# Hybrid mixer of a two-layer decoder trunk: a prologue of one token tile, norm weights applied at the turned output, layer norm as two VectorE passes

### What is the reference?

```python
def hybrid_mixer(x, cos, sin, w_in, b_igate, b_fgate, mlstm_norm, q_norm, kv_norm, w_uq, w_ukv, w_out):
    h = x @ w_in                              # q, k, v, o (512 each), gates 4+4, c_q 256, c_kv 128, k_r 64
    q_m, k_m, v_m, o_m, i_pre, f_pre, c_q, c_kv, k_r = jnp.split(h, offs, axis=-1)
    hm = mlstm_chunkwise(q, k * 128**-0.5, v, i_pre + b_igate, f_pre + b_fgate)   # 4 heads of 128
    hm = rms_norm(hm.transpose(0, 2, 1, 3), mlstm_norm.reshape(4, 128))
    y_m = (hm * jax.nn.sigmoid(o_m)).reshape(B, S, 512)
    q = rms_norm(c_q, q_norm) @ w_uq          # rope on 64 of 192 columns of each head
    kv = rms_norm(c_kv, kv_norm) @ w_ukv
    y_a = causal_attention_blocked(qh, kh, v)
    return jnp.concatenate([y_m, y_a], axis=-1) @ w_out

x = layer_norm(DEEPNORM_ALPHA * x + y, ln_mix_g[layer], ln_mix_b[layer])
```

### What does the change do?

The prologue handles the first tile alone; the second tile's items stand in rounds 0 to 3, places 1 and 11 to 19. VectorE's weight setup (`dve_mixer_setup`) moves from ahead of the prologue into it, behind the item G2. All eight input blocks get a buffer of their own, and the table of the first tile is stored and loaded ahead of blocks 4 to 7. The heads' norm weights, which were multiplied into the first half of `w_out` (staged in float32), are multiplied in when Y is emptied; all of `w_out` comes by one casting DMA. The mixer's layer norm was: ScalarE (x * rstd - mean * rstd), GpSimd times g, VectorE plus b; it is now VectorE (x - mean) * g, then VectorE (times rstd) + b, with GpSimd computing rstd from two small operations and not three. The weight casts for the MLPs move two rounds later, the cast of a coming tile's input one round earlier, its DMA transposes from place 0 of the tile's last round to place 10 of the round before.

```diff
 def prologue():
-    order = [("B", j, h) for j in range(4) for h in range(2)]
-    order += [("G", 0), ("G", 1), ("G", 2), ("G", 3)]
-    order += [("B", j, h) for j in range(4, 8) for h in range(2)]
-    order += [("T", 0, 0), ("T", 0, 1), ("G", 4), ("G", 5), ("C", 0), ("G", 6), ("G", 7)]
-    order += [("Q", 0, m) for m in range(8)]
-    order += [("T", 1, 0), ("T", 1, 1), ("R", 0), ("C", 1), ("R", 1), ("D", 0)]
-    order += [("Q", 1, m) for m in range(4)] + [("D", 1)] + [("Q", 1, m) for m in range(4, 8)]
-    return order + feat(0) + feat(4) + [("V", 0), ("X", 0), ("O", 0)]
+    order = [("B", j, h) for j in range(4) for h in range(2)]
+    order += [("G", 0), ("G", 1), F(0), ("G", 2), F(1), ("G", 3), F(2), F(3), F(4), ("C", 0), ("T", 0, 0), ("T", 0, 1)]
+    order += [F(5), ("R", 0), F(6), ("D", 0), F(7)]
+    return order + [("Q", 0, m) for m in range(8)] + [("V", 0), ("X", 0), ("O", 0)]
...
-        if t == 1:
-            at[13] += [(("F", 1, 2 * r), "A")]
-            at[17] += [(("F", 1, 2 * r + 1), "A")]
+        if i == 0:
+            for n in range(8):
+                at[11 + n] += [(("B", 4 + n // 2, n % 2), "AD"[n % 2])]
+        elif i == 1:
+            at[1] += [(("G", 4), "A")]
+            at[13] += [(("G", 5), "A")]
+            at[15] += [(("G", 6), "A")]
+            at[17] += [(("F", 1, 0), "A")]
+            at[19] += [(("F", 1, 1), "A")]
+        elif i == 2:
+            at[1] += [(("G", 7), "A")]
+            at[13] += [(("C", 1), "D")]
+            at[14] += [(("T", 1, 0), "D")]
+            at[15] += [(("T", 1, 1), "D")]
+            at[16] += [(("F", 1, 2), "A")]
+            at[17] += [(("F", 1, 3), "A")]
+            at[18] += [(("R", 1), "D")]
+            at[19] += [(("F", 1, 4), "A")]
+        elif i == 3:
+            at[1] += [(("F", 1, 5), "A")]
+            at[13] += [(("F", 1, 6), "A")]
+            at[14] += [(("Q", 1, 0), "A"), (("Q", 1, 4), "D")]
+            at[15] += [(("F", 1, 7), "A")]
+            at[16] += [(("Q", 1, 1), "A"), (("Q", 1, 5), "D")]
+            at[17] += [(("Q", 1, 2), "A"), (("Q", 1, 6), "D")]
+            at[18] += [(("Q", 1, 3), "A"), (("Q", 1, 7), "D")]
+            at[19] += [(("D", 1), "A")]
...
 # dve_round
-            e.tensor_copy(M.yo[:].rearrange("p c t -> p (c t)"), b[:, :].bitcast(BF16)).then_inc(s("outD"), 1)
+            tp = b[:, :].bitcast(BF16)
+            g = M.gmn[:].unsqueeze(2).broadcast_to((128, 4, 128))
+            e.tensor_tensor(M.yo[:, 0:4, :], tp[:, 0:512].rearrange("p (c t) -> p c t", c=4), g, op=ALU.mult).then_inc(s("yg"), 1)
+            e.wait_ge(s("yg"), key[1] + 1)
+            e.tensor_copy(M.yo[:, 4:8, :].rearrange("p c t -> p (c t)"), tp[:, 512:1024]).then_inc(s("outD"), 1)
...
-        if i < 0 and p == 8:
+        if i < 0 and p == P.place["G", 0][1]:
             dve_angles(e, s, M, 1)
+        if i < 0 and p == P.place["G", 2][1] + 1:
+            dve_mixer_setup(e, s, C, M, io)
...
             e.bn_aggr(st[:, 12:14], st[:, 0:12]).then_inc(s("lbn"), 1)
+            e.wait_ge(s("lbn"), 3 * b + 3)
+            e.scalar_tensor_tensor(x[:], x[:], st[:, 12:13], M.gb[:, 0, :], op0=ALU.subtract, op1=ALU.mult).then_inc(s("lg"), 1)
...
-        if i >= 1 and p == 18:
+        if i >= 1 and p == 17:
             e.wait_ge(s("lg"), b + 1)
-            e.tensor_tensor(x[:], x[:], M.gb[:, 1, :], op=ALU.add).then_inc(s("lb"), 1)
+            e.wait_ge(s("lrs"), 2 * (b + 1))
+            e.scalar_tensor_tensor(x[:], x[:], M.st[b % 2][:, 14:15], M.gb[:, 1, :], op0=ALU.mult, op1=ALU.add).then_inc(s("lb"), 1)
...
 # act_round
-        if i >= 1 and p == 15:
-            e.activation(x[:], x[:], AF.Identity, bias=M.st[b % 2][:, 15:16], scale=M.st[b % 2][:, 14:15]).then_inc(s("lnm"), 1)
...
 # pool_round
-            e.tensor_scalar(st[:, 15:16], st[:, 12:13], st[:, 14:15], -1.0, op0=ALU.mult, op1=ALU.mult).then_inc(s("lrs"), 1)
-            e.tensor_tensor(x[:], x[:], M.gb[:, 0, :], op=ALU.mult).then_inc(s("lg"), 1)
...
-        if p == 3 and 4 <= i <= 11:
-            c = i - 4
+        if p == 3 and 6 <= i <= 13:
+            c = i - 6
...
-        if p == 7 and i >= 0 and r == 1 and t + 1 < NST:
+        if p == 7 and i >= 0 and r == 0 and t + 1 < NST:
...
 # sp_round
-        if i >= 0 and p == 0 and r == 3 and t + 1 < NST:
+        if i >= 0 and p == 10 and r == 2 and t + 1 < NST:
             sp_mixer_input(e, s, M, io, k)
```

More of the change, by code:

```diff
@@ L81, in prologue, with F @@
 def prologue():
-    def feat(f0):
-        return [("F", 0, f) for f in range(f0, f0 + 4)]
+    def F(f):
+        return ("F", 0, f)
     order = [("B", j, h) for j in range(4) for h in range(2)]
-    order += [("G", 0), ("G", 1), ("G", 2), ("G", 3)]
-    order += [("B", j, h) for j in range(4, 8) for h in range(2)]
-    order += [("T", 0, 0), ("T", 0, 1), ("G", 4), ("G", 5), ("C", 0), ("G", 6), ("G", 7)]
-    order += [("Q", 0, m) for m in range(8)]
-    order += [("T", 1, 0), ("T", 1, 1), ("R", 0), ("C", 1), ("R", 1), ("D", 0)]
-    order += [("Q", 1, m) for m in range(4)] + [("D", 1)] + [("Q", 1, m) for m in range(4, 8)]
-    return order + feat(0) + feat(4) + [("V", 0), ("X", 0), ("O", 0)]
+    order += [("G", 0), ("G", 1), F(0), ("G", 2), F(1), ("G", 3), F(2), F(3), F(4), ("C", 0), ("T", 0, 0), ("T", 0, 1)]
+    order += [F(5), ("R", 0), F(6), ("D", 0), F(7)]
+    return order + [("Q", 0, m) for m in range(8)] + [("V", 0), ("X", 0), ("O", 0)]
 def item_plan():
@@ L227, in mixer_buffers @@
     M.ql.append(A.alloc("ql", [128, 4, 512], BF16))
-    M.qr = [A.alloc("qr", [128, 4, 512], BF16) for _ in range(2)]
+    M.qr = [A.alloc("qr", [128, 4, 512], BF16)]
+    off_qr = A.off
+    M.qr.append(A.alloc("qr", [128, 4, 512], BF16))
     M.tab = [A.alloc("tab", [128, 512], F32) for _ in range(2)]
@@ L276, in mixer_buffers @@
     M.Cbf = A.alloc("Cbf", [128, 4, 130], BF16)
+    spare = A.alloc("xs", [128, D], F32)
     end = A.off
@@ L282, in mixer_buffers @@
     M.krs = A.alloc("krs", [128, 8, 64], F32)
-    off = A.off
     M.xs = [A.alloc("xs", [128, D], F32) for _ in range(4)]
-    A.off = off
-    M.wos = A.alloc("wos", [128, 4, D], F32)
     assert A.off <= end
@@ L293, in mixer_buffers @@
     M.sn = [A.alloc("sn", [128, 512], F32) for _ in range(4)]
+    A.off = off_qr
+    M.xs += [A.alloc("xs", [128, D], F32), spare, M.gb[:, 0, :], M.gb[:, 1, :]]
     A.off = off_ql
@@ L332, in pool_mixer_setup @@
     w_out_v = io["w_out"].rearrange("(c p) n -> p c n", p=128)
-    e.dma_start(out=M.wout[:, 4:8, :], in_=w_out_v[:, 4:8, :]).then_inc(s("w_out"), 16)
+    e.dma_start(out=M.wout[:], in_=w_out_v).then_inc(s("w_out"), 16)
 def sp_mixer_setup(e, s, C, M, io):
@@ L344, in positions, with table @@
             e.dma_start(out=M.posi[32 * q:32 * q + 32, :], in_=src.partition_broadcast(32)).then_inc(s("posi"), 16)
+    def table(half):
+        for k in range(2):
+            e.wait_ge(s("sine"), 2 * half + k + 1)
+            e.dma_start(out=io["tab"][k, :, half * 512:(half + 1) * 512], in_=M.sn[2 * half + k][:]).then_inc(s("tabst"), 16)
+        e.wait_ge(s("tabst"), 32 * (half + 1))
+        sp_table(e, s, M, io, half)
     def block(j):
-        if j >= 4:
-            wait_full(e, s, M, ("B", j - 4, 1))
-        e.dma_start(out=M.xs[j % 4][:], in_=io["x"][j * 128:(j + 1) * 128, :]).then_inc(s("xs%d" % (j % 4)), 16)
+        e.dma_start(out=M.xs[j][:], in_=io["x"][j * 128:(j + 1) * 128, :]).then_inc(s("xs%d" % (j % 4)), 16)
     e.dma_start(out=M.frq[:], in_=io["rope_freq"]).then_inc(s("frq"), 16)
@@ L361, in sp_mixer_setup @@
     positions(1)
+    table(0)
     for j in range(4, 8):
         block(j)
[L364 to L373, removed]
+    table(1)
 STAGED = 7 * 16
@@ L497, in dve_absorb @@
         e.tensor_copy(M.wq[:, :, h * 128:(h + 1) * 128], src).then_inc(s("wabs"), 1)
[L500 to L503, removed]
 def pe_round(e, s, C, M, i):
@@ L581, in item @@
             for c in range(4):
-                op = e.transpose(b[:, c * 128:(c + 1) * 128], M.xs[j % 4][:, (4 * h + c) * 128:(4 * h + c + 1) * 128], M.idf[:])
+                op = e.transpose(b[:, c * 128:(c + 1) * 128], M.xs[j][:, (4 * h + c) * 128:(4 * h + c + 1) * 128], M.idf[:])
         elif kind == "T":
@@ L657, in item @@
                 if k == 0:
-                    e.wait_ge(s("wabs"), 8)
                     e.wait_ge(s("w_out"), 16)
@@ L779, in act_round @@
             e.activation(M.og[j % 2][:], M.og[j % 2][:], AF.Exp, scale=-1.0).then_inc(s("og"), 1)
-        if i >= 1 and p == 15:
-            b = i - 1
-            x = M.xr[b % 2]
-            e.wait_ge(s("lrs"), 3 * (b + 1))
-            e.activation(x[:], x[:], AF.Identity, bias=M.st[b % 2][:, 15:16], scale=M.st[b % 2][:, 14:15]).then_inc(s("lnm"), 1)
 def evac_feature(e, s, M, key, copy):
@@ L796, in evac_feature, with dve_round @@
     return copy(dst[:, f % 4, :])
-def dve_round(e, s, C, M, i):
+def dve_round(e, s, C, M, io, i):
     ps = C.ps
@@ L895, in dve_round @@
             empty(key)
```

(44 more changed lines are left out.)

### What does the profiler show before the change?

How to read it: one execution, slowest core, us unless ns; L and a number is a source line. 1 busy time by engine, 2 the same in 40 slices (tenths; PEclk the granted TensorE clock), 3 DMA queues, 4 the chain that set the end, 5 groups by cost and what they waited for, 6 DMA issues and landing times.

```text
span 3110.1 us, 55103 instructions; the slowest of 8 cores (3077.2 to 3110.1 us)
## 1 busy us (share of the span) xinstructions
PE 2804.0 (90%) x15672; PEld 1387.0 (45%) x15672; DVE 1964.0 (63%) x3368; ACT 1483.5 (48%) x3019; POOL 1244.7 (40%) x1514
## 2 busy tenths in 40 slices
PE   2878588899999939999999999999999999999995
PEld 1434244455555514444444444444444444444442
DVE  3444254444444337687878787878787777777774
ACT  1334255555566615455545555545554444444442
POOL 1244244434333333244544444445453333333334
PEclk9988799999999969999999999999999999999998
DMA  9247877685642155334433333375343333333323
GB/s 179 62 86 119 75 124 114 111 111 99 120 80 54 52 149 148 72 96 95 106 94 98 102 95 92 101 205 146 95 112 103 99 85 105 99 92 99 99 77 117
DMA packets 267843, 323.85 MB, mean 104 GB/s; under 512 B 106592, under 2 KB 227680, under 8 KB 265824
## 3 DMA queue, kind: packets, MB, share of 16 engines
q1 hardware_dynamic: 250400, 256.62, 30.6%
q0 software_dynamic: 17152, 63.72, 14.7%
HBM read 276.00 MB, written 109.05 MB: 124 GB/s over the span
## 4 chain that ended last, share of the span: by engine, by line
PE 75%; DVE 9%; issue 5%; DMA 3%; POOL 3%; SPq 2%; ACT 2%; DVEq 0%; POOLq 0%; ACTq 0%
PE psb L1287 34%; PE psb L1304 17%; PE psb L575 4%; PE psb L662 4%; PE psb L546 3%; PE psb L531 3%; PE psb L532 3%; PE psb L565 2%; DVE u L1436 1%; DVE xr L1452 1%; SPq L391 1%; DMA krs<-w_in 1%; DVE u L1438 1%; POOL xr L1070 1%; PE psb L1337 1%
## 5 line engine op out<-in xcount | busy, mean ns | idle before, releaser
L1287 PE MATMUL psb<-xT,wup 128*128 128x512 bf16 x5632 | 1330.0, 380 | 49.1 <-DMA wup<-wup_bf 41.6
L1376 ACT ACTIVATE u<-psb,cw 128x512 f32<-128x512 f32 x704 | 546.2, 776 | 890.1 <-PE psb L1287 885.9
L1287 PEld LDWEIGHTS psb<-xT,wup 128*128 128x128 bf16 x5632 | 547.0, 98 | 688.7 <-issue 55.8
L1527 POOL TENSOR_TENSOR hT<-u 128x512 bf16<-128x512 f32 x352 | 448.2, 1273 | 917.7 <-ACT u L1404 914.7
L1304 PE MATMUL psb<-wdn,hT 128*128 128x512 bf16 x2816 | 718.4, 379 | 19.7 <-DVE xr L1452 18.6
L1436 DVE SCALAR_TENSOR_TENSOR u<-psb,cw,u 128x511 f32<-128x511 f32 x704 | 524.2, 745 | 318.6 <-ACT halo L1377 317.6
L1438 DVE SCALAR_TENSOR_TENSOR u<-psb,cw,u 128x510 f32<-128x510 f32 x704 | 526.9, 748 | 76.4 <-DVE u L1436 3.2
L1304 PEld LDWEIGHTS psb<-wdn,hT 128*128 128x128 bf16 x2816 | 273.8, 98 | 357.6 <-issue 31.3
L752 ACT ACTIVATE PT<-psb 128x512 bf16<-128x512 f32 x528 | 302.1, 595 | 259.7 <-PE psb L532 253.2
L1404 ACT ACTIVATE u<-u 128x512 f32<-128x512 f32 x352 | 221.2, 629 | 86.5 <-DVE u L1444 86.3
L546 PE MATMUL psb<-vck,PT 128*128 128x129 bf16 x2112 | 192.4, 222 | 71.6 <-DVE yO L893 50.0
(11 more groups left out here) (225 smaller groups left out, 2800.8 us busy)
## 6 DMA issues: line engine op xcount, KB each, us to landing
wdn<-wdn_bf SPq DMA_DIRECT2D x352, 256.0 KB, 3.0
xr<-x SPq DMA_DIRECT2D x96, 512.0 KB, 4.2
x<-xr SPq DMA_DIRECT2D x64, 512.0 KB, 3.1
wup_bf<-w_up POOLq DMA_DIRECT2D x16, 1408.0 KB, 17.2
wup<-wup_bf SPq DMA_DIRECT2D x20, 1024.0 KB, 11.3
out<-xr SPq DMA_DIRECT2D x32, 512.0 KB, 3.8
wdn_bf<-w_dn POOLq DMA_DIRECT2D x8, 1408.0 KB, 17.7
x1b<-xr POOLq DMA_DIRECT2D x32, 256.0 KB, 4.6
```

Source lines behind the costliest of these rows:

```text
L1287: op = e.matmul(ps[U % 3][:, :], F.wup[:, c, c0:c0 + 128], F.xT[T % 2][:, c, :], start=c == 0, stop=c == 7)
L1376: e.activation(F.u[n % 3][:, half, :], ps[U % 3][:, :], AF.Identity, bias=F.cw[:, T // 8, jj, 3:4], scale=F.cw[:, T // 8, jj, 2:3]).then_i ...
L1527: e.tensor_tensor(F.hT[:, n % HR, :], F.u[n % 3][:, 0, :], F.u[n % 3][:, 1, :], op=ALU.mult).then_inc(s("hT"), 1)
```

### How long did it take before?

| what | value |
|---|---|
| measured time, median of 3 (lowest to highest) | 3125.31 us (3107.38 to 3571.39) |
| the profiled execution's own time | 3112.08 us |
| its span on the slowest core (core 5) | 3110.1 us |
| spans of cores 0 to 7 | 3084.5, 3079.8, 3082.0, 3078.5, 3077.2, 3110.1, 3093.6, 3078.0 us |
| TensorE busy (PE) | 2804.0 us, 90% |
| VectorE (DVE) | 1964.0 us, 63% |
| ScalarE (ACT) | 1483.5 us, 48% |
| GpSimd (POOL) | 1244.7 us, 40% |
| granted TensorE clock, core 5 | 0.964 |

### What did the forecast say?

In the mixer, TensorE wasn't the limit at first: the prologue waits for transfers, early rounds are a chain through all engines. 36 - 8 + 36 + 10 = 74 us off 3112 gives 3038; predicted 3040 us, range 3005 to 3080.

### What happened to the run time?

The kernel now needs 3.6% less time.

The changed kernel took 3000.19 us (median; 2993.31 us in the profiled execution), against 3116.35 us before on the same chips. The ratio is 0.9643, with a 95% interval of 0.9561 to 0.9725: 3.6% faster. Each of the two medians also counts one execution in which a die was slowed (3571.39 and 3515.93 us), and the ratio doesn't. On the first three times of before (3125.31 us) the ratio gives 3014 us; the median itself lies 5 us under the lower end of the forecast range.

The account below looks back on a forecast made before the run.

Parts of the forecast that it names:

- Prologue: Before round 0: two waits and the second tile's work leave, so round 0 starts near 85 to 90 us, 36 us earlier.
- the second tile's TensorE work: In the prologue: the second tile's matmuls, four G, R and the transposes, T and Q, some 25 us of TensorE, leave.
- two waits that leave: Prologue: VectorE's setup waiting for rotary weights until 42.2 us; second tile's transposes waiting for the last table store until 75.0 us.
- the 45 us at which the prediction let the q and k weights land: Prologue: the remaining work, about 40 us, can't run before these weights land, estimated at about 45 us.
- Second tile's items in rounds 0 to 3: Work moved from the prologue, mostly to where TensorE waits for the layer norm; 8 us taken back.
- Norm in the early rounds: Mixer rounds 1 to 8: of some 4 us less per round from the layer norm, about 3 us each is kept.
- the shorter chain that was named: Layer norm: 1.25 us on ScalarE and 2.35 on GpSimd, with handovers, leave the chain; some 4 us less per round.
- Norm in rounds 9 to 31: Later mixer rounds: the layer norm change keeps perhaps 12 us together, as TensorE idles little there.
- the small idle share of TensorE: From 500 to 880 us TensorE idles only 26 of 380 us, so rounds 9 to 31 keep perhaps 12 us.
- Late core: Core 5's fourth-tile transposed input landed about 28 us late; half a round more lead recovers 10 us on average.
- the root was expected to be hidden under the new pass: Layer norm: one more VectorE pass of about 1.2 us runs beside GpSimd's root.

### Why was the prediction right, and where it was too small?

The change was forecast to take 74 us off the profiled 3112 us and ended near 3000, 3.6% faster. The main cause of the outcome is the mixer's layer norm in two VectorE passes: put alone into the kernel before, it took the median core from 3080.9 to 3013.1 us, 68 of the 94.5 us; the shorter prologue with what came beside it, put in without the new norm, is worth 33 us (3048.1 us).

- **Prologue, forecast 36 us.** Right in size: round 0's mark, the start of VectorE's masked emptying of the first mLSTM product, moved from 127.8 to 88.5 us on the median core, 39 us. The prediction put some 25 us on the second tile's TensorE work and the rest on two waits that leave. On core 0 TensorE's busy time ahead of the mark fell from 67.2 to 45.7 us and its idle time from 62.4 to 45.2. But neither named wait is worth much by itself: with the weight setup put back in front, the changed kernel's prologue grew by 3.3 us, and with the rotary tables' staging taken out of the second tile's memory, the old prologue fell by 4.1 us. Behind each stood another: the load of the second half's positions (45.6 us), VectorE's angles, then the gates' items. No run shows the 45 us at which the prediction let the q and k weights land and hold up the rest: after the change the first two products with them ran at 32.3 and 35.3 us, and TensorE then stood for 19.5 us, until 58.0 us, for ScalarE's emptying of a bank, which stood behind VectorE's angles. So the start was forecast right, but not for the reasons given, and in part by luck. What is left of the 39 us, the work that left and the new order of the items, wasn't measured apart.
- **Second tile's items in rounds 0 to 3, forecast 8 us given back.** With the edits beside them they cost 13 us under the new norm (76.4 us without them, 89.5 with) and 2.5 us under the old (91.5 and 94.0). Items moved into idle time are free only as long as the idle time is there. The norm's own gain in these rounds is 15 us, where the prediction had counted about 9.
- **Norm in the early rounds, forecast 3 us a round.** Rounds 4 to 8 went from 134.4 to 119.9 us, 2.9 us a round: right. With the norm's last add alone moved into the next round and every pass kept they took 127.2 us, so about half of this gain, too, came with the order of VectorE's queue and not only with the shorter chain that was named.
- **Norm in rounds 9 to 31, forecast 12 us.** This is the step that failed. From round 9's mark to round 31's the time fell by 32 us (685.8 to 653.9 us), and by 31 with the new norm alone. The prediction took the small idle share of TensorE as a sign that little of the chain is exposed there, and gave no working for the 12 us. What it left out is where the norm's passes stand in the queues. At the end of about half of the rounds GpSimd's 2.35 us product of the norm stood ahead of an unrelated root that VectorE waited for, and VectorE's 1.2 us add of the norm stood ahead of the division that releases TensorE's next values product. Moving that one add (and its store) into the next round, with every pass of the old norm kept, took rounds 9 to 27 from 592.2 to 567.6 us on the median core; the new norm alone gives 567.1. TensorE's wait for the division fell from 19.8 to 9.5 us on core 0 by the move, and to 2.8 by the new norm. So most of the late gain is order and not work saved: VectorE is even busy 29 us longer in that stretch after the change. That the two totals agree so well is partly chance: on core 0 they are 569.2 and 563.1 us, and in rounds 28 to 30 the move gave 2.6 us where the new norm gave 6.2. TensorE's wait for the division and for ScalarE's exponentials fell from 30.1 to 2.6 us in these 19 rounds of core 0. Some was given back: its wait for the turned rows (`ckvT`) rose from 7.8 to 14.0 us, as the new first pass stands ahead of that emptying.
- **TensorE's clock, not forecast.** In the same stretch TensorE was busy 544.1 us before and 535.2 after for the same 4029 matmuls, at a mean granted clock of 0.98 and 0.99 of the higher level, 2.4 GHz; in rounds 4 to 8 the clock rose from 0.92 to 0.95. With the add alone moved it was 535.7 us at 0.99. The idle gaps at the round's start were shorter in both kernels. Of the 22.7 us that the move took off these rounds of core 0, 14.4 are TensorE's idle time and 8.3 its busy time. By the Trainium skill (TensorE: Matmul & The Clock Gate, section "Part 1: The HAM clock gate") the array's clock is gated down to 1.2 GHz when TensorE has been idle. The traces go with it: before, on core 0, TensorE idled 28.4 of 91.6 us in rounds 0 to 3 at a granted clock of 0.85, and 47.9 of 591.9 us in rounds 9 to 27 at 0.98. But no run here changed the gaps alone at equal order of work.
- **The end, not forecast.** From round 31's mark to the end, which holds the last round and the unchanged MLPs, the median core took 2034.1 us against 2040.7; the new norm alone gives 3.7 us of that. The rest wasn't traced further.
- **Late core, forecast 10 us.** The slowest core ended 29 us behind the median core in the profiled execution before and 3.9 to 26.1 us in eleven others, 15 us on average; after, 5.2, 8.5 and 10.7 us, 8 on average. That is some 7 us. With the transfers put back to their old timing in the changed kernel, core 5 fell 40 us behind in round 8, as it had by 29 us before. But with the old timing and only the norm's add moved, the slowest core ended 4.2 to 7.9 us behind in three executions, so what the lead is worth stays open.

### What carries over to other kernels?

When engines work through in-order queues, look at what stands ahead of the one instruction that the busiest engine needs next, whether it belongs to the same chain or not: a 1.2 us add stood ahead of the division that released TensorE, and moving it by eight places gave 1.6% with no work saved. A busy share above 90% doesn't say that such a wait is harmless. The list of who waited for whom names the instruction, and the timelines of the engines named there, at a moment when TensorE did wait, show what was ahead of it. The longest wait near by needn't be the one that counts: the add's own waits of 3.3 us for GpSimd fell in rounds in which TensorE didn't wait for the division. Two changes that fill or remove the same idle time don't add up in full (67.8 and 32.8 us alone, 94.5 together), and a removed wait uncovers the one behind it (3 and 4 us for two waits that the chain before showed as 30 us and, in two pieces, 21 us long).

### What did the runs show of the hardware?

VectorE and GpSimd held each other up where both worked on two SBUF operands at a time. GpSimd's root of one number per partition (L1061 before, L1075 after) took 573 ns before and 1317 ns after, where it starts beside VectorE's first pass of the norm. Groups of core 0 in rounds 9 to 27, before and after:

```profile
L1061 POOL TENSOR_TENSOR st<-st,mh 128x1 f32<-128x1 f32 x19 | 10.9, 573 | 3.1 <-POOL st L1059 0.4
```

```profile
L1075 POOL TENSOR_TENSOR st<-st,mh 128x1 f32<-128x1 f32 x19 | 25.0, 1317 | 2.8
```

and one such place in time, after:

```profile
425.41 1.31 DVE L967 SCALAR_TENSOR_TENSOR xr<-xr,st,gb 128x1024 f32<-128x1024 f32 x1
...
425.83 1.32 POOL L1075 TENSOR_TENSOR st<-st,mh 128x1 f32<-128x1 f32 x1
```

GpSimd's 1.32 us end 0.43 us behind VectorE's pass, less than the 0.57 us that the root took before: most of it ran when that pass was done. In the other direction the norm's add, 1.22 us at its old place, took 1.62 us on average when it was moved into the next round, where GpSimd's products run:

```profile
L966 DVE TENSOR_TENSOR xr<-xr,gb 128x1024 f32<-128x1024 f32 x19 | 30.7, 1615 | 0.0
```

So "beside" isn't free: the root was expected to be hidden under the new pass, and was run behind it. The Trainium skill (SBUF — State Buffer, section "Summary: rules for kernel authors") says that with two SBUF inputs on VectorE, while GpSimd reads SBUF, the second one to issue "fully blocks" until the first is finished; these rows agree. It didn't hold up the norm's second pass, four places later, which has no idle time ahead of it.
